# Output projection, residual, norm, transposes and expert scores of a transformer block as one stage over token tiles

## What was changed

`project_back`, `rms_to_channels` and the score products of `router` become one stage, `back_and_logits`, for this place (`project_back` stays for the second block). The ring holds the first column block of the output weights; the second is loaded and split in a buffer of its own that was free. PE runs the first block of three tiles ahead, then, tile by tile, the second block, the transposes of the tile before, the scores of the tile before that, and the first block of a later tile. DVE adds products to the residual straight from PSUM; ACT squares and sums a tile, DVE scales it; each normed tile is stored by itself. `router` begins with the scores in SBUF, and the loads of all four first experts no longer wait. The ring has one block fewer, so later stages number their blocks one lower.

```diff
+def back_and_logits(nc, m, a, acts, x_dram, first):
+    x, second = m.b3, m.b4
+    NL = GROUPS + EXPERTS
+    with ExitStack() as ctx:
+        sem = lambda n: nc.alloc_semaphore(fresh(n))
+        sb = lambda n, s, d=F32: ctx.enter_context(nc.sbuf_tensor(n, s, d))
+        halves = lambda i: second[:, 2 * i:2 * i + 2, :].rearrange("p a n -> p (a n)").rearrange("p (k n) -> p k n", n=HALF)
+        low2, high2 = [halves(h) for h in range(2)], [halves(2 + h) for h in range(2)]
+        w = sb("w_router", [P, KT, NL])
+        xn, hT = [sb(f"x_normed{s}", [P, D]) for s in range(2)], [sb(f"x_channels{s}", [P, KT, P]) for s in range(2)]
+        ss, root, inv, eps = sb("x1_ss", [P, TT]), sb("x1_root", [P, TT]), sb("x1_inv", [P, TT]), sb("x1_eps", [P, 1])
+        ps = ctx.enter_context(nc.psum_tensor("ps_back_tiles", [P, 8, HALF], F32))
...
+        mod = Modulation(nc, ctx, m, a, (0, 1), [m.gate_mix[:, :], m.gate_ffn[:, :]])
+        block = ctx.enter_context(nc.Block())
+        @block.gpsimd
+        def _(pool):
+            mod.load(pool)
+        @block.sync
+        def _(sp):
+            for h in range(2):
+                sp.dma_start(low2[h], a["gla_w_o"][0][h * D // 2:(h + 1) * D // 2, HALF:D].rearrange("(k p) n -> p k n", p=P))\
+                    .then_inc(second_loaded[h], 16)
+                if h == 0:
+                    for t in range(2):
+                        sp.dma_start(x[:, t, :], x_dram[t * P:(t + 1) * P, :]).then_inc(arrived[t], 16)
+            for t in range(2, TT):
+                sp.dma_start(x[:, t, :], x_dram[t * P:(t + 1) * P, :]).then_inc(arrived[t], 16)
+            sp.dma_start(w[:, :, 0:GROUPS], a["moe_w_group"][0].rearrange("(p k) n -> p k n", k=KT)).then_inc(w_arrived, 16)
+            sp.dma_start(w[:, :, GROUPS:NL], a["moe_w_expert"][0].rearrange("(p k) n -> p k n", k=KT)).then_inc(w_arrived, 16)
+            for t in range(TT):
+                sp.wait_ge(scaled, t + 1)
+                sp.dma_start(m.xn_dram[t * P:(t + 1) * P, :], xn[t % 2][:, :]).then_inc(xn_stored[t % 2], 16)
+                if t == 5:
+                    m.ring.issue(sp, 2 * first + 4)
+            for s in range(2):
+                sp.wait_ge(xn_stored[s], 16 * (TT // 2))
+        @block.tensor
+        def _(pe):
+            def back(b, t):
+                if t == 0:
+                    if b == 0:
+                        pe.wait_ge(m.ring.split, 2 * first + 2)
+                    else:
+                        pe.wait_ge(second_split, 2)
+                if t >= 2:
+                    pe.wait_ge(back_added[b], t - 1)
+                high, low = ((m.ring.high, m.ring.low), (high2, low2))[b]
+                for h in range(2):
+                    for k in range(4):
+                        for i, j in ((0, 0), (0, 1), (1, 0)):
+                            last = pe.matmul(ps[:, 2 * b + t % 2, :], R(acts[i](4 * h + k)[:, t * P:(t + 1) * P]),
+                                             R((high, low)[j][h][:, k, :]), start=(h == k == i == j == 0),
+                                             stop=(h == 1 and k == 3 and i == 1))
+                last.then_inc(back_ready[b], 1)
+            def turn(t):
+                pe.wait_ge(scaled, t + 1)
+                if t >= 1:
+                    pe.wait_ge(channels, 2 * t)
+                for k in range(KT):
+                    last = pe.transpose(ps[:, 4 + k // 4, k % 4 * P:(k % 4 + 1) * P], xn[t % 2][:, k * P:(k + 1) * P], m.ident[:, :])
+                last.then_inc(turned, 1)
+            def logits(t):
+                if t == 0:
+                    pe.wait_ge(w_arrived, 32)
+                pe.wait_ge(channels, 2 * t + 2)
+                for k in range(KT):
+                    last = pe.matmul(ps[:, 6 + t // 4, (t % 4) * NL:(t % 4 + 1) * NL], hT[t % 2][:, k, :], w[:, k, :],
+                                     start=(k == 0), stop=(k == KT - 1))
+                last.then_inc(logits_done, 1)
+            for t in range(3):
+                back(0, t)
+            for t in range(TT):
+                back(1, t)
+                if t >= 1:
+                    turn(t - 1)
+                if t >= 2:
+                    logits(t - 2)
+                if t + 3 < TT:
+                    back(0, t + 3)
+                if t + 3 == TT - 1:
+                    pe.wait_ge(back_ready[0], TT)
+                    for h in range(2):
+                        m.ring.release(pe)
+            turn(TT - 1)
+            logits(TT - 2)
+            logits(TT - 1)
+        @block.scalar
+        def _(act):
+            for i in range(2):
+                m.ring.make_high(act, 2 * first + i)
+            for h in range(2):
+                act.wait_ge(second_loaded[h], 16)
+                act.activation(R(high2[h]), low2[h], ACT.Copy).then_inc(second_high, 1)
+            act.wait_ge(eps_made, 1)
+            for t in range(TT):
+                act.wait_ge(back_added[1], t + 1)
+                if t >= 2:
+                    act.wait_ge(turned, t - 1)
+                    act.wait_ge(xn_stored[t % 2], 16 * (t // 2))
+                act.activation(xn[t % 2][:, :], x[:, t, :], ACT.Square, accum_out=ss[:, t:t + 1])
+                act.drain()
+                act.activation(root[:, t:t + 1], ss[:, t:t + 1], ACT.Sqrt, scale=1.0 / D, bias=eps[:, 0:1]).then_inc(rooted, 1)
+        @block.vector
+        def _(dve):
+            dve.memset(eps[:, :], EPS).then_inc(eps_made, 1)
+            for i in range(2):
+                m.ring.make_low(dve, 2 * first + i)
+            def add(b, t):
+                cols = slice(b * HALF, (b + 1) * HALF)
+                dve.wait_ge(arrived[t], 16)
+                dve.wait_ge(back_ready[b], t + 1)
+                dve.tensor_tensor(x[:, t, cols], ps[:, 2 * b + t % 2, :], x[:, t, cols], ALU.add).then_inc(back_added[b], 1)
+            def scale(t):
+                dve.wait_ge(rooted, t + 1)
+                dve.reciprocal(inv[:, t:t + 1], root[:, t:t + 1])
+                dve.drain()
+                dve.tensor_scalar(xn[t % 2][:, :].rearrange("q (k p) -> q k p", k=KT), x[:, t, :].rearrange("q (p k) -> q k p", k=KT),
+                                  inv[:, t:t + 1], None, ALU.mult).then_inc(scaled, 1)
+            def channels_out(t):
+                dve.wait_ge(turned, t + 1)
+                if t >= 2:
+                    dve.wait_ge(logits_done, t - 1)
+                for b in range(2):
+                    dve.tensor_tensor(hT[t % 2][:, 4 * b:4 * b + 4, :], ps[:, 4 + b, :].rearrange("p (k n) -> p k n", k=4),
+                                      m.ffn_cols[:, 4 * b:4 * b + 4, None].to_broadcast([P, 4, P]), ALU.mult).then_inc(channels, 1)
+            add(0, 0)
+            for h in range(2):
+                dve.wait_ge(second_high, h + 1)
+                dve.tensor_tensor(R(low2[h]), low2[h], rounded(high2[h]), ALU.subtract).then_inc(second_split, 1)
+            add(0, 1)
+            add(0, 2)
+            for t in range(TT):
+                add(1, t)
+                mod.add(dve, 2 * t, 2 * t + 1)
+                if t >= 1:
+                    channels_out(t - 1)
+                scale(t)
+                mod.add(dve, 2 * t + 1, 2 * t + 2)
+                if t + 3 < TT:
+                    add(0, t + 3)
+            channels_out(TT - 1)
+            for b in range(2):
+                dve.wait_ge(logits_done, 4 * b + 4)
+                dve.tensor_copy(m.logits[:, 4 * b:4 * b + 4, :], ps[:, 6 + b, 0:4 * NL].rearrange("p (t n) -> p t n", t=4))
...
 def router(nc, m, a):
-    hT = m.b1
...
-        lg = sb("logits", [P, TT, NL])
+        lg = m.logits
...
         @block.sync
         def _(sp):
-            sp.dma_start(w[:, :, 0:GROUPS], a["moe_w_group"][0].rearrange("(p k) n -> p k n", k=KT)).then_inc(w_arrived, 16)
-            sp.dma_start(w[:, :, GROUPS:NL], a["moe_w_expert"][0].rearrange("(p k) n -> p k n", k=KT)).then_inc(w_arrived, 16)
             load_bias_rows(sp, a, ada_rows, (0, 1), ada_arrived)
             for h in range(2):
                 load_expert(sp, m, a, h * PAIRS, h)
-            sp.wait_ge(logits_ready, 1)
             for h in range(2):
                 load_expert(sp, m, a, 1 + h * PAIRS, 2 + h)
 
         @block.tensor
         def _(pe):
-            pe.wait_ge(w_arrived, 32)
-            for t in range(TT):
-                for k in range(KT):
-                    last = pe.matmul(ps[:, t // 4, (t % 4) * NL:(t % 4 + 1) * NL], hT[:, k, t * P:(t + 1) * P], w[:, k, :],
-                                     start=(k == 0), stop=(k == KT - 1))
-            last.then_inc(logits_ready, 1)
             pe.wait_ge(assigned, 1)
...
         @block.vector
         def _(dve):
-            dve.wait_ge(logits_ready, 1)
-            for h in range(2):
-                dve.tensor_copy(lg[:, 4 * h:4 * h + 4, :], ps[:, h, 0:4 * NL].rearrange("p (t n) -> p t n", t=4))
-            dve.drain()
             for t in range(TT):
                 dve.max(gmx[:, t, :], lg[:, t, 0:GROUPS])
...
```

(29 more changed lines are left out.)

## What the kernel has to compute

```python
def gla_mixer(h, ...):
    ...
    o = o * lax.rsqrt(jnp.mean(o * o, axis=-1, keepdims=True) + EPS) * out_norm
    o = o.reshape(bsz, seq, vd) * jax.nn.silu(r)
    return o @ w_o

def hier_moe(h, w_group, w_expert, w1, w3, w2):
    ...
    g_logits = xf @ w_group
    e_logits = (xf @ w_expert).reshape(n_tok, MOE_GROUPS, MOE_PER_GROUP)
    ...  # group by argmax, top 2 experts of the group, silu(x @ w1[e]) * (x @ w3[e]) @ w2[e]

def first_block(x, ...):
    ...
        x = x + gla_mixer(h, ...)
        h = rmsnorm(x, ffn_norm[i])
        x = x + hier_moe(h, ...)
    return rmsnorm(x, final_norm)
```

## Baseline

| what | value |
|---|---|
| median of 3 runs | 2943.65 us (2925.32 to 2945.26) |
| profiled execution | 2939.3 us, span 2937.2 us |
| mean granted TensorE clock | 0.891 |
| PE busy | 2421.7 us (82%) |
| PEld busy | 1719.7 us (59%) |
| DVE busy | 1191.8 us (41%) |
| ACT busy | 762.8 us (26%) |
| DMA | 416.16 MB, mean 142 GB/s |

### Profiler output for the unedited kernel

The page is one execution under the profiler, slowest core; times in us unless marked ns, Lnnn a source line. Parts: engine busy times, 40 slices in busy tenths (PEclk is TensorE's granted clock), DMA queues, the critical chain, the costliest instruction groups (busy, mean ns, idle before and its releaser), DMA issues. The chain is left out here.

```text
span 2937.2 us, 30779 instructions
## 1 busy us (share of the span) xinstructions
PE 2421.7 (82%) x11073; PEld 1719.7 (59%) x11073; DVE 1191.8 (41%) x2190; ACT 762.8 (26%) x1221; POOL 116.4 (4%) x163
## 2 busy tenths in 40 slices
PE   3999874876888778739998777879799989599897
PEld 1788632656332323226886665648688867488775
DVE  4400156453111111143532455544577632566623
ACT  3221224210000000045211014541244421344321
POOL 0000000000211111100000000000000000000000
PEclk9999977885999989969999568979799999799999
DMA  4011201344899999943134000013433332233232
GB/s 136 29 43 62 96 0 57 134 153 183 327 417 416 413 408 410 394 146 115 43 112 143 31 0 28 10 54 111 143 93 93 95 106 93 101 95 97 86 109 84
DMA packets 157211, 416.16 MB, mean 142 GB/s; under 512 B 21191, under 2 KB 66478, under 8 KB 140748
## 3 DMA queue, kind: packets, MB, share of 16 engines
q1 hardware_dynamic: 139852, 371.06, 34.1%
q0 software_dynamic: 17280, 44.07, 4.4%
HBM read 389.61 MB, written 45.38 MB: 148 GB/s over the span
## 5 line engine op out<-in xcount | busy, mean ns | idle before, releaser
L2390 PE MATMUL ps_up<-big_rounded,weight_ring_rounded 128*128 128x512 f32 x2112 | 495.3, 397 | 16.9 <-DVE weight_ring_rounded L2272 16.9
L2390 PEld LDWEIGHTS ps_up<-big_rounded,weight_ring_rounded 128*128 128x128 f32 x2112 | 400.7, 190 | 111.1 <-issue 9.0
L1231 PE MATMUL ps_hid<-big,gatheredT 128*64 128x512 f32 x1024 | 263.3, 673 | 77.0 <-DMA big<-in_moe_w_dram 75.5
L2513 PE MATMUL ps_down<-weight_ring_rounded,hidden_rounded 128*128 128x512 f32 x1056 | 250.6, 399 | 24.2 <-DVE weight_ring_rounded L2272 24.2
L2272 DVE TENSOR_TENSOR weight_ring_rounded<-weight_ring,weight_ring_rounded 128x1024 fp32r<-128x1024 f32 x132 | 160.4, 1223 | 239.6 <-ACT weight_ring_rounded L2266 238.2
L2513 PEld LDWEIGHTS ps_down<-weight_ring_rounded,hidden_rounded 128*128 128x128 f32 x1056 | 200.9, 190 | 73.9 <-DVE weight_ring_rounded L2272 25.0
L1231 PEld LDWEIGHTS ps_hid<-big,gatheredT 128*64 128x64 f32 x1024 | 90.3, 155 | 248.8 <-issue 247.0
L2266 ACT ACTIVATE weight_ring_rounded<-weight_ring 128x1024 fp32r<-128x1024 f32 x132 | 138.4, 1057 | 239.7 <-DMA weight_ring<-in_w_down_dram 174.2
L359 PE MATMUL ps_back<-weight_ring_rounded,big_rounded 128*128 128x512 f32 x768 | 183.2, 401 | 14.5 <-DVE weight_ring_rounded L315 14.5
L315 DVE TENSOR_TENSOR weight_ring_rounded<-weight_ring,weight_ring_rounded 128x2048 fp32r<-128x2048 f32 x32 | 73.0, 2291 | 267.9 <-ACT weight_ring_rounded L310 267.9
L359 PE MATMUL ps_mix_in<-big_rounded,weight_ring_rounded 128*128 128x512 f32 x768 | 179.5, 395 | 0.0
(11 more groups left out here) (400 smaller groups left out, 2833.9 us busy)
## 6 DMA issues: line engine op xcount, KB each, us to landing
big<-in_moe_w_dram SPq DMA_DIRECT2D x192, 1024.0 KB, 19.7
weight_ring<-in_w_up_dram SPq DMA_DIRECT2D x176, 256.0 KB, 3.0
weight_ring<-in_w_down_dram SPq DMA_DIRECT2D x88, 256.0 KB, 2.8
ada_piece<-in_w_ada_dram POOLq DMA_DIRECT2D x32, 512.0 KB, 4.1
weight_ring<-in_gla_w_in_dram SPq DMA_DIRECT2D x12, 1024.0 KB, 5.0
weight_ring<-in_w_in_dram SPq DMA_DIRECT2D x12, 1024.0 KB, 5.3
big<-in_x_dram SPq DMA_DIRECT2D x16, 512.0 KB, 7.9
contribution_now<-contributions SPq DMA_DIRECT2D x16, 512.0 KB, 4.8
```

The costliest lines, as they stand in the source:

```text
L1231: last = pe.matmul(B.psU[rows_of_half(h), s, :].rearrange("p (w n) -> p w n", w=2), B.xT[s][:, k, rows_of_half(h)], m.w13[u][:, :, k, :], ...
L2390: last = pe.matmul(ps[:, 4 * s + n, :], R(weights[i][:, k, c * P:(c + 1) * P]), R(m.hT[j](2 * q + k)), start=(q == k == i == j == 0), stop ...
L2513: last = pe.matmul(ps[:, t, c, :], u[i][:, k, t * P:(t + 1) * P], R(weights[j][:, c, :]), start=(k == i == j == 0), stop=(k == FT - 1 and ...
```

## On the chip

Run time went down by 1.0%.

The kernel takes 2906.65 us (median of 10 runs, 2898.03 to 2917.59) against 2936.03 us before (10 runs): ratio 0.9897, 95% interval 0.9878 to 0.9917, or 30 us (24 to 36) less.

What follows compares the result with a forecast made beforehand. The limit was taken as PE's chain from gated heads to scores, idle stretches included. Savings of 26 + 14 less 2.3, 3.5 and 1.5 gave about 33 us, so 2911 us, between 2896 and 2927.

Steps and rivals of the forecast that it cites:

- idle stretches removed: Between gated heads and scores: PE's idle stretches of 19.90 and 6.13 us go, saving 26.0 us.
- scores and transposes at full clock: Among dense products, scores take 14 to 16 us, saving 12; transposes take 8.5 us, saving 2.
- first product waits for both halves of the weights: At the merged stage's start: one more weight split ahead of the first product, costing 2.29 us.
- last tile in line at the end: At the stage's end: the last tile's norm, 2.5 us, with add and copies perhaps 3.5 us beyond PE's own work.
- stage boundary and copy of the scores: At the last stage boundary: 1.5 us allowed for what else it and the copy of the scores take.
- the second column block's split and the direct adds would not stall TensorE: In the merged stage: both fit under the 5.7 us of products per tile and block, so no stall expected.
- the slow scores: Scores before the change: granted clock 0.50 after the idle stretch (0.51 there), 0.215 us a record; dense products would surround them.
- The route of the gain to the end: After the scores: choosing experts and the experts' stage begin as much earlier as the scores do; all about 33 us count.
- The strongest way to no gain: VectorE's fixed order makes PE wait some 4 us in each of eight tiles; time stays about 2944 us; within 1%: 0.37.

## Review

### Why the prediction was right in its sum, and which terms were mis-sized

The forecast was a gain of 33 us, from 2943.65 (three runs) to 2911 us, between 2896 and 2927. The kernel measured 2906.65 us against 2936.03 before (ten runs each), and its gain is 30 us with an interval of 24 to 36; in the two traces the changed stretch is 33.6 us shorter (174.8 to 141.2). From 2936.03 the same sum gives 2903 us, as near on the other side. The forecast put 0.60 on more than 1% faster and 0.37 on within 1%; the interval of the gain, 0.8 to 1.2%, does not decide between the two. The direction, the size and the path were right. That the sum came so near is in part luck: scores and transposes gave 3.6 us more than forecast, the stage's end cost 4.5 us more, and the stage boundary 1.6 us less.

The main cause is that TensorE no longer stands idle between the products, the transposes and the scores, 26.0 us, and that its clock no longer falls there. The 19.90 us ahead of the transposes are gone because the norm of a tile now runs on ScalarE and VectorE while TensorE multiplies other tiles. The 6.13 us ahead of the scores, which ended with the arrival of the router's weights, are gone because the merged stage loads these weights under its products. With the idle time went the low clock that followed it: the 128 score records took 27.58 us at a granted clock of 0.50, and took 0.107 us each at 1.00 where they ran among products. Two runs bear on it. With the merged stage kept but each tile's transposes and scores put right behind its own products, so that TensorE waited 3.82 and 1.38 us in each tile, the kernel took 2970.27 us, 1% more than before the change. With the old order kept and unused products put into the idle stretches, the scores took 14.41 us and the kernel 0.9959 (0.9939 to 0.9980) of its time before. In that trace scores and transposes took 14.4 us less (the scores 13.2, the transposes 1.25), and the stage, whose scores began 2.6 us later, 10.7 us less. So the clock by itself is worth about 11 to 14 us of the stage's 33.6.

How much of the gain needs the new order was not separated. In the trace before, the granted clock was back at 1.00 under the transposes, and fell again in the 6.13 us ahead of the scores. So the scores' low clock came of that short stretch, and not of the 19.90 us at 0.51 to which the forecast laid it. The weights for which this stretch waited were asked for only when the scores' own stage began. Busy time by stretch in the kernel before (PE, PEld, DVE, ACT, POOL, then granted clock, DMA share, GB/s), and from the timeline of SP:

```profile
648.50:651.00 2.50, 2.46 (x12) 2.46 (x13) 1.20 (x2) 0.00 (x0) 0.00 (x0) 0.50 0.64 261
...
654.00:657.00 3.00, 3.00 (x25) 2.42 (x23) 3.00 (x5) 0.00 (x0) 0.00 (x0) 1.00 1.02 411
...
659.20:662.00 2.80, 0.00 (x0) 0.00 (x0) 1.90 (x3) 0.61 (x1) 0.00 (x0) 1.00 0.21 76
662.00:665.30 3.30, 0.00 (x0) 0.00 (x0) 0.00 (x0) 0.67 (x1) 0.00 (x0) 0.73 0.84 132
665.30:668.00 2.70, 2.69 (x13) 2.69 (x13) 0.00 (x0) 0.00 (x0) 0.00 (x0) 0.50 0.82 322
```

```profile
662.07 0.66 SPq L1032 DMA_DIRECT2D w_router<-in_moe_w_expert_dram  x1
```

Loading the router's weights a stage earlier in the old order is thus a smaller change that might give part of the gain. The scores could then begin with their stage at 661.38 us, when the clock was still at 1.00, in place of 665.31: an estimate from these rows is up to 17 us, 3.9 of waiting and 13.2 of clock. No run tried it.

Term by term, from the traces:

| term | forecast, us | measured, us |
|---|---|---|
| idle stretches removed | -26 | -26.0 |
| scores and transposes at full clock | -14 | -17.6 if all of them ran so (27.58 to 8 x 1.71, 10.64 to 8 x 0.87) |
| first product waits for both halves of the weights | +2.3 | +2.4 (18.3 to 20.7 behind the first transpose of the gated heads) |
| last tile in line at the end | +3.5 | +8.0 (3.26 and 0.30 idle, 4.4 at the low clock) |
| stage boundary and copy of the scores | +1.5 | -0.1 (0.94 to 0.80) |
| products themselves | 0 | -0.3 (91.35 to 91.05: the 107.70 us up to 648.61 less 0.30 idle, 7 x 0.87 and 6 x 1.71) |
| sum | -33 | -33.6 |

- The transposes gained more than the clock gives. The forecast had 8.5 us for all 64 at full clock; in the old order, at a granted clock of 1.00 behind unused products, they took 9.39 us in place of 10.64. Among the products of other tiles eight of them take 0.87 us from start to start, 7.0 us for all.
- That the second column block's split and the direct adds would not stall TensorE held: between 540.91 and 648.6 us it is idle for 0.30 us.
- The step that missed is the end of the stage, forecast as 3.5 us for the last tile's norm. TensorE waited 3.26 us there (and 0.30 us once earlier); what the forecast left out is the clock behind this wait. It was granted at 1.00 before it and at 0.50 behind it, and the last transposes and two tiles' scores took 1.97 and 6.94 us. With 14 unused products in that wait they took 1.03 and 3.69. So the same effect that the forecast credited to the middle of the stage was forgotten at its end. Part of the wait is VectorE's order: the root of the last tile was ready at 648.34 us and its scaling began at 650.68, and in between VectorE stood for a piece of conditioning weights (1.25 us in all), summed it and copied the tile before.
- For the slow scores the forecast named the idle stretch ahead of them and the lack of dense products around them, and did not choose. With the scores of seven tiles in one row behind the last product, nothing between them and no idle time ahead of them, 112 records took 12.62 us at a granted clock of 1.00. So it was the idle time ahead of them that counted, and not the lack of products between them. With that row the stage was 5.4 us shorter, but the next stage took 2.0 us longer, and the total (ratio 0.9865, 0.9836 to 0.9894) is not told apart from the changed kernel's. Nor were transfers what slowed the scores: in the old order with unused products they ran at 1.00 beside a DMA share of 0.95, and before at 0.50 beside 0.23 in a stretch of their row.
- The route of the gain to the end was right: the choice of experts takes 39.4 us (39.2 before), the experts' stage with its weight transfers 567.6 (569.8 before), and the loads of the last two experts, which no longer wait for the scores, change nothing that can be seen there.
- The strongest way to no gain, VectorE making TensorE wait about 4 us in each tile through its fixed order, did not occur with this order. Where each tile's transposes and scores stood right behind its own products, waits of 5.2 us made a tile 9.6 us longer (23.3 in place of 13.7): the forecast priced such a wait by its length alone and left out the clock behind it.

The page "TensorE: Matmul & The Clock Gate" of the Trainium skill, in its Part 1, puts the rule so: "the default state is throttled, and activity releases the throttle". By that rule the runs agree: unused products raised the clock for the scores behind them (27.58 to 14.41 us), and a wait of 3.26 us was followed by 0.50. In one point the measurement decides against it: not all activity released the clock, as 27.58 us of scores without a gap stayed at 0.50 to their end.

The two profiled spans differ by 40.9 us, more than the stage gives. 7.3 us of that are in the second mixer, whose code is unchanged. Its state-space stretch was granted 0.61 of the clock before, 0.69 after, and 0.53 in the run with 14 unused products in the last wait, where projections and state space took 484.1 us (475.7 before, 468.5 after). One profiled pair is therefore no measure of the total; the interval over ten runs is.

### What to carry to other kernels

When a norm stands between two matrix stages, go tile by tile only if TensorE has other tiles' products to run meanwhile: here the merged stage made the kernel 30 us faster, or, with each tile's norm in line, about 30 us slower than separate stages. Price TensorE's idle time twice, once for itself and once for the work behind it at half clock, and look for it at the end of the pipeline too, where the last tile has nothing to hide under. Small products that are independent of that last tile can stand there: kept back for it, the scores shortened the stage by another 5.4 us, though the total did not show it beyond its interval.

### What was not expected of the hardware

Two things. A row of 112 score records with only 72 columns each ran at a granted clock of 1.00 to its end, where I expected it to slow down. The scores kept the low level as steadily: 128 of them in a row, with no gap, stayed at 0.50 for 27.58 us in the kernel before, while the transposes ahead of them had begun at 0.50 and ended at 1.00.

And the small matrix-vector products of the choice of experts began at the high clock in some traces and at the low one in others. That stage took 39.2 to 39.4 us in the four traces in which they began high, and 41.4 to 41.8 in the three in which they were low from the first. Two of these three are the runs that shortened the end of the stage before (the scores in a row behind the last product, 14 unused products in the last wait). But the clock at that end does not decide it: with unused products in the old order the scores also ended at 1.00, and 39.3 us followed; with the norm in line they ended at 0.50, and 41.8 us followed. What decides it is open. Timeline of PE for the same product, in the changed kernel, with the scores in a row, in the old order with 14 and 4 unused products, and with the norm in line:

```profile
675.19 0.38 PE L525 MATMUL ps_mod<-ones,ada_bias_rows 1*128 1x1 f32 x2
```

```profile
670.39 0.58 PE L525 MATMUL ps_mod<-ones,ada_bias_rows 1*128 1x1 f32 x2
```

```profile
698.75 0.38 PE L530 MATMUL ps_mod<-ones,ada_bias_rows 1*128 1x1 f32 x2
```

```profile
742.11 0.58 PE L525 MATMUL ps_mod<-ones,ada_bias_rows 1*128 1x1 f32 x2
```
